# The expert input stage with a ring of three split-weight buffers, made two chunks ahead

**Profile.** How to read it: one execution, slowest core, us unless ns; L and a number is a source line. 1 busy time by engine, 2 the same in 40 slices (tenths; PEclk the granted TensorE clock), 3 DMA queues, 4 the chain that set the end, 5 groups by cost and what they waited for, 6 DMA issues and landing times. The chain is left out here.

```text
span 4189.2 us, 60711 instructions
## 1 busy us (share of the span) xinstructions
PE 3859.8 (92%) x21534; PEld 3457.5 (83%) x21534; DVE 2630.6 (63%) x5384; ACT 1359.1 (32%) x1748; POOL 594.4 (14%) x516
## 2 busy tenths in 40 slices
PE   7989999878849969799999999999979999999999
PEld 6878777656538759688888888888869999999999
DVE  1313344346553358757786877777767777788887
ACT  1113333335541131123343424242423333333332
POOL 0000000000000000022222232323212222222221
PEclk7779999999979979899999999999989999999999
DMA  4411111111133311256777685958699999999997
GB/s 172 157 60 52 53 52 40 34 46 40 48 107 107 108 63 40 78 193 210 230 239 256 211 286 181 308 168 301 191 311 357 345 345 348 330 389 346 347 346 274
DMA packets 373028, 813.75 MB, mean 194 GB/s; under 512 B 30704, under 2 KB 207600, under 8 KB 369520
## 3 DMA queue, kind: packets, MB, share of 16 engines
q1 hardware_dynamic: 299120, 542.84, 37.6%
q0 software_dynamic: 73728, 268.47, 18.7%
HBM read 681.69 MB, written 129.50 MB: 194 GB/s over the span
## 5 line engine op out<-in xcount | busy, mean ns | idle before, releaser
L85 PE MATMUL s_ps_a<-back_dense_hi,s_u_hi 128*128 128x512 f32 (+1 forms) x2048 | 715.0, 349 | 47.2 <-DVE s_u_lo L1500 31.9
L85 PE MATMUL c_ps_y<-c_wa_hi,c_v_hi 128*128 128x384 f32 x2048 | 686.6, 335 | 30.1 <-DVE c_wa_lo L1832 30.1
L86 PE MATMUL s_ps_a<-back_dense_lo,s_u_hi 128*128 128x512 f32 (+1 forms) x2048 | 697.6, 341 | 0.0
L87 PE MATMUL s_ps_a<-back_dense_hi,s_u_lo 128*128 128x512 f32 (+1 forms) x2048 | 693.7, 339 | 0.0
L86 PE MATMUL c_ps_y<-c_wa_lo,c_v_hi 128*128 128x384 f32 x2048 | 685.2, 335 | 0.0
L87 PE MATMUL c_ps_y<-c_wa_hi,c_v_lo 128*128 128x384 f32 x2048 | 685.1, 335 | 0.0
L1812 ACT ACTIVATE c_v_hi<-c_v_raw 128x1024 fp32r<-128x1024 f32 x256 | 271.7, 1061 | 657.9 <-PE c_ps_y L87 616.5
L1440 POOL DMA_INDIRECT s_row<-in_u_rows,back_expert x128 | 159.3, 1245 | 2266.4 <-DVE back_expert L1602 1823.7
L85 PEld LDWEIGHTS s_ps_a<-back_dense_hi,s_u_hi 128*128 128x128 f32 x2048 | 391.3, 191 | 96.1 <-DVE s_u_lo L1500 33.3
L1830 DVE TENSOR_TENSOR c_v_lo<-c_v_raw,c_v_hi 128x1024 fp32r<-128x1024 f32 x256 | 313.6, 1225 | 195.4 <-ACT c_v_hi L1812 179.8
L87 PEld LDWEIGHTS s_ps_a<-back_dense_hi,s_u_lo 128*128 128x128 f32 x2048 | 388.7, 190 | 46.8
(11 more groups left out here) (317 smaller groups left out, 7018.3 us busy)
## 6 DMA issues: line engine op xcount, KB each, us to landing
c_v_raw<-in_v SPq DMA_DIRECT2D x256, 512.0 KB
s_u_raw<-in_u SPq DMA_DIRECT2D x130, 512.0 KB
act_scratch<-s_a SPq DMA_DIRECT2D x128, 384.0 KB
gm_scratch<-s_gm SPq DMA_DIRECT2D x48, 1024.0 KB
c_a<-act_scratch SPq DMA_DIRECT2D x256, 192.0 KB
c_g<-gm_scratch SPq DMA_DIRECT2D x256, 192.0 KB
a_w<-in_w_ada SPq DMA_DIRECT2D x16, 1024.0 KB, 4.7
q_raw<-in_w_pq SPq DMA_DIRECT2D x17, 512.0 KB, 3.6
```

The lines of the kernel that those rows point to most:

```text
L85: nc.tensor.matmul(out, w_hi, x_hi, start=first, stop=False)
L86: nc.tensor.matmul(out, w_hi, x_lo, start=False, stop=False)
L87: return nc.tensor.matmul(out, w_lo, x_hi, start=False, stop=last)
```

**Old kernel.**

- median of 3 runs: 4186.23 us (4182.61 to 4192.26)
- span of the profiled execution: 4189.2 us
- TensorE busy: 3859.8 us, 92%
- VectorE busy: 2630.6 us, 63%
- ScalarE busy: 1359.1 us, 32%
- products of the changed stage: from 1765.1 to 3085.2 us of the span
- from 1800 to 1900 us (changed stage, no one-hot products): 573 matmuls, granted clock 1.00
- from 3400 to 3500 us (`combine`, 384 columns): 579 matmuls, granted clock 1.00
- from 2300 to 2400 us (changed stage): TensorE busy 95.37, VectorE 81.84, ScalarE 39.70 us
- stores of `a`, chunks with gate stores: issued at 2268.72, 2277.12 and 2285.52 us
- stores of `a`, hot chunks: issued at 2355.94, 2368.72 and 2381.53 us

**Reference program.**

```python
expert, gate = the 16 best of each of 8 heads, softmax of their scores
act = jax.nn.gelu(jnp.einsum('td,thkd->thk', hc, u[ec]))     # hc: tokens, ec: their experts
y   = jnp.einsum('thk,thkd->td', gc * act, v[ec])            # gc: their gates
```

**Modification.**

`u_hi` and `u_lo` have three buffers instead of two, and both are made for chunk j + 2 at the place where chunk j + 1 was made. `u_raw` keeps two buffers, and the load of chunk c + 2 stays where it is in SyncE's order. The 768 tokens are multiplied as 384 and 384 columns instead of 512 and 256. The ring of gathered rows goes from five to four, `y` of the second gathered group moves to `combine`, and the two surplus loads at the end fall away.

```diff
-    R = 5
+    R = 4
+    AHEAD = 2
+    RING = AHEAD + 1
+    W = TD // 2
...
-        u_hi = m.sb("u_hi", [P, 2, KD, P], F32R)
-        u_lo = m.sb("u_lo", [P, 2, KD, P], F32R)
+        u_hi = m.sb("u_hi", [P, RING, KD, P], F32R)
+        u_lo = m.sb("u_lo", [P, RING, KD, P], F32R)
...
-            def chunk(c, s):
-                sp.wait_ge(u_lo_done, c + 1)
-                sp.dma_start(u_raw[:, s], u_chunk(c + 2)).then_inc(u_in[s], 16)
+            def chunk(c, s, ahead=True):
+                if ahead:
+                    sp.wait_ge(u_lo_done, c + 1)
+                    sp.dma_start(u_raw[:, s], u_chunk(c + 2)).then_inc(u_in[s], 16)
                 sp.wait_ge(act_done, c + 3)
                 sp.dma_start(io["act_scr"][c], a[:, s]).then_inc(a_stored[s], 16)
...
-            def chunk(base, half, j, extra):
-                s, n = j % 2, (j + 1) % 2
-                act.wait_ge(u_in[n], half + 16 * ((j + 1) // 2 + 1))
-                act.wait_ge(a_ready, base + (j + 2))
-                nc.scalar.activation(u_hi[:, n], u_raw[:, n], ACT.Copy).then_inc(u_hi_done, 1)
+            def chunk(base, half, j, extra, ahead=True):
+                s, n = j % 2, (j + AHEAD) % RING
+                if ahead:
+                    act.wait_ge(u_in[s], half + 16 * (j // 2 + 2))
+                    act.wait_ge(a_ready, base + (j + 2))
+                    nc.scalar.activation(u_hi[:, n], u_raw[:, s], ACT.Copy).then_inc(u_hi_done, 1)
                 extra()
                 act.wait_ge(a_ready, base + (j + 3))
                 act.wait_ge(a_stored[s], half + 16 * (j // 2 + 1))
-                nc.scalar.activation(a[:, s], ps_a[:, s, 0:TD], ACT.Gelu_apprx_tanh).then_inc(act_done, 1)
+                nc.scalar.activation(a[:, s].rearrange("p (h t) -> p h t", h=2), ps_a[:, s, :, 0:W], ACT.Gelu_apprx_tanh).then_inc(act_done, 1)
...
-                base = LEAD + 2
                 for j in range(BODY):
-                    next_lo = lambda: lo((j + 1) % 2, BODY * tt + (base + j))
+                    next_lo = lambda: lo(j + AHEAD, BODY * tt + LEAD)
...
-                    for c0, c1 in split_columns(TD):
-                        last = product3(nc, ps_a[:, s, c0:c1], u_hi[:, s, k], u_lo[:, s, k], keep.dense_hi[:, k, c0:c1], keep.dense_lo[:, k, c0:c1],
+                    for h in range(2):
+                        cols = slice(h * W, (h + 1) * W)
+                        last = product3(nc, ps_a[:, s, h, 0:W], u_hi[:, n, k], u_lo[:, n, k], keep.dense_hi[:, k, cols], keep.dense_lo[:, k, cols],
                                         k == 0, k == KD - 1)
```

More of the change, by code:

```diff
@@ L1362, in activate_and_select @@
         w = m.sb("w", [P, SEL])
-        ps_a = m.ps("ps_a", [P, 2, T])
+        ps_a = m.ps("ps_a", [P, 2, 2, HALF])
         ps_t = m.ps("ps_t", [P, HALF])
@@ L1426, in _ @@
                     gates_out(j, slice(TD - P, TD))
-                chunk(NK - REST + j, j % 2)
+                chunk(NK - REST + j, j % 2, j + AHEAD < REST)
             for s in range(2):
-                sp.wait_ge(u_in[s], 16 * (NK // 2 + 1))
+                sp.wait_ge(u_in[s], 16 * (NK // 2))
                 sp.wait_ge(a_stored[s], 16 * (NK // 2 + 1))
@@ L1449, in _ @@
             act.sem_inc(g_stored, 16 * PARTS)
-            act.wait_ge(u_in[0], 16)
-            nc.scalar.activation(u_hi[:, 0], u_raw[:, 0], ACT.Copy).then_inc(u_hi_done, 1)
-            def chunk(base, half, j, extra):
-                s, n = j % 2, (j + 1) % 2
-                act.wait_ge(u_in[n], half + 16 * ((j + 1) // 2 + 1))
-                act.wait_ge(a_ready, base + (j + 2))
-                nc.scalar.activation(u_hi[:, n], u_raw[:, n], ACT.Copy).then_inc(u_hi_done, 1)
+            for c in range(AHEAD):
+                act.wait_ge(u_in[c], 16)
+                nc.scalar.activation(u_hi[:, c], u_raw[:, c], ACT.Copy).then_inc(u_hi_done, 1)
+            def chunk(base, half, j, extra, ahead=True):
[4 more added lines that the diff above has]
+                    nc.scalar.activation(u_hi[:, n], u_raw[:, s], ACT.Copy).then_inc(u_hi_done, 1)
                 extra()
@@ L1493, in _, with lo @@
             for j in range(REST):
-                chunk(NK - REST, 16 * (NK - REST) // 2, j, lambda: exponent(STEPS * (DENSE + 1), j))
+                chunk(NK - REST, 16 * (NK - REST) // 2, j, lambda: exponent(STEPS * (DENSE + 1), j), j + AHEAD < REST)
         @block.vector
         def _(dve):
-            def lo(s, count):
-                dve.wait_ge(u_hi_done, count)
-                nc.vector.tensor_tensor(u_lo[:, s], u_raw[:, s], u_hi[:, s].bitcast(F32), ALU.subtract).then_inc(u_lo_done, 1)
+            def lo(j, base):
+                s, n = j % 2, j % RING
+                dve.wait_ge(u_hi_done, base + (j + 1))
+                nc.vector.tensor_tensor(u_lo[:, n], u_raw[:, s], u_hi[:, n].bitcast(F32), ALU.subtract).then_inc(u_lo_done, 1)
             def hot(tt, g):
@@ L1626, in take @@
                             dve.wait_ge(used, done)
-                            nc.vector.scalar_tensor_tensor(out=keep.y[:, 0], in0=row[:, s], scalar=w[:, col], in1=keep.y[:, 0],
+                            nc.vector.scalar_tensor_tensor(out=keep.y[:], in0=row[:, s], scalar=w[:, col], in1=keep.y[:],
                                                            op0=ALU.mult, op1=ALU.add).then_inc(used, 1)
@@ L1658, in body @@
                             choice.ready()
-            lo(0, 1)
+            for c in range(AHEAD):
+                lo(c, 0)
             nc.vector.memset(keep.y[:], 0.0).then_inc(y_zero, 1)
@@ L1670, in _ @@
                     rows.take(LEAD_UNITS // (LEAD - PARTS), True)
-                lo((j + 1) % 2, j + 2)
+                lo(j + AHEAD, 0)
             with dve.Fori(0, HALF_BODIES) as tt:
@@ L1683, in _ @@
                 choice.part(j)
-                if j + 1 < REST:
-                    lo((j + 1) % 2, NK - REST + j + 2)
+                if j + AHEAD < REST:
+                    lo(j + AHEAD, NK - REST)
                 rows.take(1, False)
@@ L1690, in quarter @@
             def quarter(c, j, q):
-                s = j % 2
+                s, n = j % 2, j % RING
                 if q == 0:
@@ L1752, in combine @@
         w = m.sb("w", [P, SEL])
+        y = m.sb("y", [P, D])
         ps_y = m.ps("ps_y", [P, KD, HALF])
@@ L1756, in combine @@
             "v_hi_done", "v_lo_done", "gated", "wa_hi_done", "wa_lo_done", "y_used", "x1_in", "y_ready", "out_done", "stored", "passed"))
-        consts_in, tok_in, used, dots_gelu, w_done = (m.sem(x) for x in ("consts_in", "tok_in", "used", "dots_gelu", "w_done"))
+        consts_in, tok_in, used, dots_gelu, w_done, y_zero = (m.sem(x) for x in ("consts_in", "tok_in", "used", "dots_gelu", "w_done", "y_zero"))
         block = ctx.enter_context(nc.Block())
@@ L1819, in _ @@
                 if h == 0:
+                    nc.vector.memset(y[:], 0.0).then_inc(y_zero, 1)
                     dve.wait_ge(tok_in, 16)
                 else:
+                    dve.wait_ge(y_zero, 1)
                     dve.wait_ge(dots_gelu, 1)
@@ L1839, in _ @@
                             dve.wait_ge(used, RING * i + (SEL + s))
-                            nc.vector.scalar_tensor_tensor(out=keep.y[:, 1], in0=row[:, s], scalar=w[:, col], in1=keep.y[:, 1],
+                            nc.vector.scalar_tensor_tensor(out=y[:], in0=row[:, s], scalar=w[:, col], in1=y[:],
                                                            op0=ALU.mult, op1=ALU.add).then_inc(used, 1)
@@ L1859, in chunk @@
                     if last:
-                        nc.tensor.transpose(ps_y[:, k, W:HALF], keep.y[:, h, k * P:(k + 1) * P], ident[:]).then_inc(y_ready, 1)
+                        nc.tensor.transpose(ps_y[:, k, W:HALF], (keep.y, y)[h][:, k * P:(k + 1) * P], ident[:]).then_inc(y_ready, 1)
                 if not last:
@@ L1925, in build @@
         keep.gate = b.sb("gate", [P, GATHERED, PH * TOPK])
-        keep.y = b.sb("y", [P, GATHERED, D])
+        keep.y = b.sb("y", [P, D])
         activate_and_select(nc, io, keep)
@@ L1936 @@
     "w_ga": (KD + 1, P, KD * P), "w_gb": (KD + 1, P, KD * P), "w_oa": (KD, P, PAIRS * P), "w_ol": (KD, P, KD * P), "w_out": (KD + 2, P, KD * P),
-    "w_pq": (2 * PH + 1, P, KD * P), "keys": (P, 2 * PH * NK), "iota": (P, NK), "u": (NK + 2, P, KD * P), "v": (NK, P, D),
+    "w_pq": (2 * PH + 1, P, KD * P), "keys": (P, 2 * PH * NK), "iota": (P, NK), "u": (NK, P, KD * P), "v": (NK, P, D),
     "u_rows": (NEXP, D),
@@ L1981, in layout @@
     u = a["peer_u"][0].reshape(NK, NK, KD, P).transpose(0, 3, 2, 1).reshape(NK, P, KD * P)
-    out["u"] = np.concatenate([u, u[:2]])
+    out["u"] = np.ascontiguousarray(u)
     out["u_rows"] = np.ascontiguousarray(a["peer_u"][0])
```

**Forecast.** The changed stage was taken as bound by TensorE; 138 us in chunks with gate stores plus 326 in hot chunks minus 16 gave about 450 us more, 4635 us, 8 times in 10 between 4440 and 4800.

**Effect.** Slower: a run takes 11.8% more time than it did.

The changed kernel takes 4679.32 us (median of 4 runs, 4674.62 to 4687.81) against 4187.42 us in the same comparison: 1.1178 times as long, with an interval of 1.1162 to 1.1194, or 492 us more. The profiled execution has a span of 4686.0 us. Its changed stage runs from 1765.8 to 3580.3 us, 1814.5 us where it was 1320.1: the 494 us are all there.

What follows compares the result with a forecast made beforehand.

Steps and rivals of the forecast that it cites:

- The main cause: Changed stage: ScalarE's copy now follows the gelu that releases its load, so load time enters the loop; 138 plus 326 us.
- nothing else costs much: Rest of the change: the shorter row ring and the moved clearing of `y` should cost little; no size given.
- The chunks with gate stores: 46 chunks: gelu, issue, load of 8.3 us and copy make a loop of 11.4 us against 8.4; 138 us more.
- The hot chunks: 48 hot chunks: with a load estimated at 6 us the copy comes 6.8 us later, 326 us on TensorE's path.
- The small gain: Changed stage: earlier weights win about 5 us and halves of 384 columns about 11 us; 16 us taken off.

**Why the prediction was right, and which term was mis-sized.**

The prediction said slower by about 450 us, 4635 us, within 4440 to 4800. The kernel became slower by 492 us, 4679.32 us. The changed stage works through 128 chunks of experts, most of them in six bodies of 18. The first eight chunks of a body carry stores of gates, from the second body on, as do the last eight of all; chunks 9 to 16 of a body, called hot, carry one-hot products.

**The main cause held.** SyncE issues the load of chunk j + 2 behind the gelu of chunk j - 1, and the copy of that chunk into its high part (a product is made from a high and a low part of each chunk) had become ScalarE's next instruction after that gelu. ScalarE then waited for every load, 890.4 us in all where it had waited 105.5. With the load moved one chunk earlier and all else of the change kept, the kernel took 4184.23 us against 4186.97 before the change: the place of the load carries the whole 492 us. What stands behind a wait on ScalarE is late as well: in one hot chunk TensorE had the first one-hot product done at 2543.4 us, and its eviction, the copy that ScalarE makes of it, started at 2547.71, right behind the copy of the high part, which had waited until 2546.75. The Trainium skill, "TensorE: Matmul & The Clock Gate", section "Architectural detail: the array is 16× 32×32, not 1× 128×128", says that ScalarE and VectorE are strictly first in, first out. The trace agrees, with this eviction 4.3 us late.

**That nothing else costs much held.** With the weights made one chunk ahead again, and the halves of 384 columns, the ring of four rows and the moved clearing kept, the kernel took 4185.92 us.

**The chunks with gate stores were sized right.** The loop of gelu, store, load and copy was put at 3.0 us more in each, 138 us. The 40 in five bodies took 12.4 us each instead of 9.2, 128 us more, and the last eight 15 us more, 143 in all. In a body of the changed kernel the load took 8.8 us (median) from issue to landing there, where 8.3 was assumed.

**The hot chunks were mis-sized, by two errors that partly cancel.** The prediction put 6.8 us on each, 326 us, all of it from a load of 6 us. They lost 361 us, 7.5 each. The load took 4.5 us (median of one body), so in the 42 hot chunks behind a body's first the copy came 5.2 us later, 5.98 us behind the start of the gelu instead of 0.75. TensorE's wait for the one-hot operands rose from 24.3 to 294.7 us, 5.6 us a hot chunk. The term that was left out is the clock: after 5 us without work TensorE was granted half its clock, 0.50, for some 6 us, and from the copy to the next gelu these chunks took 14.38 us instead of 12.04, 2.3 us more. A run with matmuls added that nobody reads shows that this is the clock: in the 28 of the 42 chunks in which they held it at 0.99 or 1.00, that stretch took 12.04 us again. The Trainium skill names the pattern: "TensorE: Matmul & The Clock Gate", section "HAM oscillation — how this bites in real kernels", tells of a kernel whose wait for a load in every tile lowers the clock each time, so that each tile starts slowly. The trace agrees, with 0.50 after 5.24 us of idle time here. That the sum came within 42 us of the measured loss is partly luck: a load put too long stood in for a clock put at nothing.

**The small gain was not seen in the times.** Some 16 us were taken off for the halves and the earlier weights. The halves do raise the rate, 348 matmuls in 60 us instead of 344, and with the load one chunk earlier TensorE's waits for the low part fell from 31.9 to 27.2 us. In the one profiled execution of each kernel, the stage took 1303.5 us in that kernel where it took 1320.1 before, 16.6 less; but that execution, 4176.84 us, is among the fastest of its ten. By the medians this kernel, everything of the change but the late load, stands at 0.9993 of the kernel before, with an interval of 0.9982 to 1.0004, at most some 7.5 us faster. What became of the gain is open.

**What to carry to other kernels.**

When work is moved one step ahead in an engine's order, move what feeds it by the same step: here the copy moved a chunk ahead, its load did not, and a transfer that had a whole chunk to land had none. To find such a case before it runs, write down for each wait which instruction releases it and how long before it that one is issued; if the releaser stands right behind this engine's own last instruction, the latency is in the loop. With a load issued one chunk earlier, in buffers that were already there, the kernel got back 495 us (4679.32 to 4184.23). The Trainium skill, "DMA: Bandwidth & Descriptors", section "Rules for kernel authors", says to issue a DMA early and to wait on its semaphore late. These two runs agree.

**What was not expected of the hardware.**

A wait of 5.24 us on TensorE was followed by some 6 us at a granted clock of 0.50, and in the 42 hot chunks behind a body's first the mean clock of a chunk was 0.76 to 0.91. Twenty matmuls that nobody reads, put into the wait, kept it at 0.99 or 1.00 in 28 of these chunks. From the copy to the next gelu those took 12.04 us instead of 14.38, although they are more work; over all 42 the chunks became 1.5 us shorter, and the whole kernel 31 us.
